# The opening of a hybrid layer: gate weights loaded behind the first weight tile, and the first projection ahead of the gate products

## What was changed

- The load of the gate weights is issued behind that of the first weight tile, no longer between x tiles 4 and 5. ScalarE's high part of them moves from behind tile 2 to behind tile 5, VectorE's low part from behind tile 3 to behind tile 6.
- GpSimd splits the first weight tile in four quarters, behind the `rstd` of tiles 5, 6, 7 and 8, where it made two halves behind 6 and 7.
- TensorE runs the 8 parts of the first projection piece behind the transposes of tiles 3, 4, 5 and 6, two each, where it ran three behind tile 6, three behind tile 7 and two behind tile 8. Half of the first gate piece goes behind tile 7 and half behind tile 8, where they stood behind 4 and 5.
- VectorE takes the low parts of tile 3 ahead of the scaling of tile 4.
- ScalarE takes the first projection piece from PSUM behind the high part of tile 7, and the first gate piece behind all tiles.

```diff
--- before.py
+++ after.py
@@ -263,7 +263,7 @@
             sp.wait_ge(w_low, n - 1)
         sp.dma_start(raw[n % 2][:, :, 0:src.shape[-1]], src).then_inc(raw_loaded[n % 2], 16)
 
-    LOW_PARTS = 4
+    LOW_PARTS, FIRST = 4, 4
 
     def project_part(pe, n, kind, early=0, met=None, quarters=None):
         idx, part = divmod(n, PARTS)
@@ -455,11 +455,11 @@
         load_x(1)
         for i in range(2, 5):
             load_x(i)
-        sp.dma_start(gate_raw[:, :, :], w_in_v[:, :, AB_COLS:AB_COLS + 2 * HEADS]).then_inc(gate_in, 16)
         load_x(5)
         for i in range(6, NC):
             load_x(i)
         load_tile(0, tile_cols("gd", GD_KINDS[0], 0))
+        sp.dma_start(gate_raw[:, :, :], w_in_v[:, :, AB_COLS:AB_COLS + 2 * HEADS]).then_inc(gate_in, 16)
         sp.wait_ge(cleared, 1)
         sp.dma_start(rows[0:48, :], conv_w.rearrange("l j (b c) -> (l j b) c", c=P)).then_inc(rows_in, 16)
         sp.dma_start(rows[56:64, :], lb_logits.rearrange("l (b c) -> (l b) c", c=P)).then_inc(rows_in, 16)
@@ -564,22 +564,22 @@
             pool.tensor_copy(mask_odd[:, :, GC - 1, :], flipped[:, 0:LEVELS, :])
             pool.tensor_copy(mask_diag[:, GC - 1, :], flip_diag)
 
-        def first_split(half):
-
-            ks = slice(half * KT // 2, (half + 1) * KT // 2)
-            if not half:
+        def first_split(part):
+
+            ks = slice(part * KT // FIRST, (part + 1) * KT // FIRST)
+            if not part:
                 pool.wait_ge(raw_loaded[1], 16)
             pool.tensor_copy(wh[0][:, ks, :], raw[1][:, ks, :]).then_inc(first_high, 1)
-            pool.wait_ge(first_high, half + 1)
+            pool.wait_ge(first_high, part + 1)
             pool.tensor_tensor(wl[0][:, ks, :], raw[1][:, ks, :], wh[0][:, ks, :].bitcast(F32), ALU.subtract
                                ).then_inc(first_low, 1)
 
         for i in range(NC):
             rstd_tile(i)
-            if i >= NC - 3 and i < NC - 1:
-                first_split(i - NC + 3)
+            if i >= NC - FIRST:
+                first_split(i - NC + FIRST)
         pool.sem_inc(w_high, 1)
-        pool.wait_ge(first_low, 2)
+        pool.wait_ge(first_low, FIRST)
         pool.sem_inc(w_low, 1)
         early_low(1)
         pool.memset(blk_inv[:, :], 0.0).then_inc(blk_set, 1)
@@ -652,12 +652,12 @@
                 high_part(i, half)
             if i + AHEAD < NC:
                 square_tile(i + AHEAD)
-            if i == 2:
+            if i == 5:
                 act.wait_ge(gate_in, 16)
                 act.copy(gate_h, gate_raw[:, :, :]).then_inc(gate_high, 1)
-            if i == 6:
-                take_gate(0)
-        take_gd_front(act, 0, split=False)
+            if i == 7:
+                take_gd_front(act, 0, split=False)
+        take_gate(0)
         early_high(1)
         take_gate(1)
         act.wait_ge(prm_in, 32)
@@ -764,11 +764,13 @@
         dve.wait_ge(nrow_in, 16)
         scale_tile(0)
         for i in range(NC):
-            if i + 1 < NC:
+            if i + 1 < NC and i != 3:
                 scale_tile(i + 1)
             for half in range(2):
                 low_part(i, half)
             if i == 3:
+                scale_tile(i + 1)
+            if i == 6:
                 dve.wait_ge(gate_high, 1)
                 dve.tensor_tensor(gate_l, gate_raw[:, :, :], gate_h.bitcast(F32), ALU.subtract).then_inc(gate_low, 1)
         lower_bounds()
@@ -852,8 +854,8 @@
                 t0, tw = PIECES[g]
                 if part == 0 and j == 0:
                     u_ready(t0 + tw)
-                if idx == 0 and part % (PARTS // 2) == 0:
-                    pe.wait_ge(first_low, 2 * part // PARTS + 1)
+                if idx == 0 and part % (PARTS // FIRST) == 0:
+                    pe.wait_ge(first_low, FIRST * part // PARTS + 1)
                 project_part(pe, n, "front", 1 if j else 0)
 
         def u_ready(t1):
@@ -881,6 +883,7 @@
         for half in range(2):
             pe.matmul(nrow[half][:, :], pick[:, :], nraw[:, 512 * half:512 * half + 512], start=True, stop=True
                       ).then_inc(nrow_all, 1)
+        EARLY = {3: range(0, 2), 4: range(2, 4), 5: range(4, 6), 6: range(6, PARTS)}
         for i in range(NC):
             w = rows_of(i)
             for half in range(2):
@@ -890,11 +893,10 @@
                     c0 = (4 * half + k) * P
                     last = pe.transpose(ap[:, k * P:k * P + w], xt[i][0:w, c0:c0 + P], ident[0:w, 0:w])
                 last.then_inc(done, 1)
-            if i in (4, 5):
-                gate_piece(0, range(4 * (i - 4), 4 * (i - 4) + 4))
-            if i in (6, 7):
-                project(range(3 * (i - 6), 3 * (i - 6) + 3))
-        project(range(6, PARTS))
+            if i in EARLY:
+                project(EARLY[i])
+            if i >= 7:
+                gate_piece(0, range(4 * (i - 7), 4 * (i - 7) + 4))
         gate_piece(1)
         pe.wait_ge(rows_in, 64)
         ap, done = take(pe, front, "rows")
```

## The computation

```python
D_MODEL = 1024; SEQ = 1024; N_META = 16
def hybrid_layer(h, norm_w, w_in, ...):
    u = rmsnorm(h, norm_w)                       # 1040 tokens (16 meta tokens first)
    proj = jnp.einsum('btd,dc->btc', u, w_in)    # 4*512 + 4*512 + 8 columns
    hg_q, hg_f, hg_i, hg_z, gd_qkv, gd_z, gd_a, gd_b = jnp.split(proj, cuts, axis=-1)
    ...
    qkv = jax.nn.silu(causal_conv(gd_qkv, conv_w))
    g = -jnp.exp(gdn_A_log) * jax.nn.softplus(gd_a + gdn_dt_bias)   # the gates
    beta = jax.nn.sigmoid(gd_b)
    ...                                          # two chunked recurrences
    return jnp.einsum('btc,cd->btd', y, w_out)
```

## The kernel as it stood

| | |
|---|---|
| time, median of 3 runs | 690.31 us (689.39 to 690.49) |
| time of the profiled execution | 691.43 us |
| span of its profile | 689.8 us |
| TensorE matmul busy | 671.6 us, 97% |
| VectorE / ScalarE / GpSimd busy | 406.0 / 324.2 / 364.8 us |
| TensorE waiting, span 0 to 103 us | 3.9 us for `norm_raw`, 1.6 us for the low part of the gate weights, 1.4 us for scaled x tiles |

### Profiler output for the unedited kernel

The page is one execution under the profiler, slowest core; times in us unless marked ns, Lnnn a source line. Parts: engine busy times, 40 slices in busy tenths (PEclk is TensorE's granted clock), DMA queues, the critical chain, the costliest instruction groups (busy, mean ns, idle before and its releaser), DMA issues. The chain is left out here.

```text
span 689.8 us, 13133 instructions
## 1 busy us (share of the span) xinstructions
PE 671.6 (97%) x4585; PEld 641.3 (93%) x4585; DVE 406.0 (59%) x983; ACT 324.2 (47%) x918; POOL 364.8 (53%) x575
## 2 busy tenths in 40 slices
PE   6999999999999999999999999999999999999995
PEld 4799999999999999989999999899999998888884
DVE  7736446278782372687833635878426157856266
ACT  6644441646654416456545254556452354242333
POOL 4446433358782343477824243778442558866324
PEclk9899999999999999999999999999999999999998
DMA  8735233321214347432648332013253324212014
GB/s 276 71 41 88 19 47 75 36 32 32 38 33 63 56 74 37 22 27 34 40 57 72 69 44 31 6 36 51 55 93 137 90 77 176 85 55 85 1 61 183
DMA packets 64005, 44.96 MB, mean 65 GB/s; under 512 B 17447, under 2 KB 59045, under 8 KB 63941
## 3 DMA queue, kind: packets, MB, share of 16 engines
q1 hardware_dynamic: 63764, 43.81, 36.0%
q10 hardware_dynamic: 176, 0.33, 0.1%
HBM read 35.88 MB, written 7.65 MB: 63 GB/s over the span
## 5 line engine op out<-in xcount | busy, mean ns | idle before, releaser
L283 PE MATMUL proj<-uTh,w_high 128*128 128x352 f32 (+4 forms) x768 | 262.3, 341 | 0.0
L283 PE MATMUL proj<-uTh,w_low 128*128 128x352 f32 (+4 forms) x768 | 245.9, 320 | 0.0
L283 PE MATMUL proj<-uTl,w_high 128*128 128x352 f32 (+4 forms) x768 | 245.5, 320 | 0.0
L283 PEld LDWEIGHTS proj<-uTh,w_high 128*128 128x128 f32 x768 | 145.2, 189 | 0.2
L283 PEld LDWEIGHTS proj<-uTl,w_high 128*128 128x128 f32 x768 | 145.2, 189 | 0.0
L283 PEld LDWEIGHTS proj<-uTh,w_low 128*128 128x128 f32 x768 | 144.4, 188 | 0.0
L326 POOL TENSOR_TENSOR w_low<-w_raw,w_high 128x256 fp32r<-128x256 f32 (+1 forms) x48 | 70.2, 1472 | 46.6 <-DVE decay L379 27.3
L1355 POOL TENSOR_TENSOR level_k<-hg_k,f_suffix 128x64 f32<-128x64 f32 (+1 forms) x144 | 62.1, 451 | 12.2 <-PE mix L1846 6.2
L1684 DVE SCALAR_TENSOR_TENSOR conv_out<-conv_in,hg_taps,conv_out 128x352 f32<-128x352 f32 (+2 forms) x81 | 57.9, 715 | 0.0
L1365 POOL TENSOR_TENSOR f_suffix<-f_suffix,f_prefix 128x192 f32<-128x192 f32 (+2 forms) x84 | 47.9, 570 | 18.8 <-DVE f_prefix L1629 4.8
L194 POOL TENSOR_SCALAR gd_ss<-gd_ss 128x3 f32<-128x3 f32 (+1 forms) x28 | 7.2, 258 | 69.1 <-ACT gd_sq L2088 38.5
(11 more groups left out here) (333 smaller groups left out, 1417.0 us busy)
## 6 DMA issues: line engine op xcount, KB each, us to landing
w_raw<-in_w_in SPq DMA_DIRECT2D x32, 512.0 KB, 8.5
x_tile<-in_x SPq DMA_DIRECT2D x8, 512.0 KB, 8.8
w_raw<-y_scratch SPq DMA_DIRECT2D x8, 384.0 KB, 4.1
decay<-gamma_scratch SPq DMA_DIRECT2D x4, 576.0 KB, 3.8
landing<-in_w_out SPq DMA_DIRECT2D x4, 512.0 KB, 7.7
landing<-in_x SPq DMA_DIRECT2D x3, 512.0 KB, 7.5
out_y<-landing SPq DMA_DIRECT2D x3, 512.0 KB, 2.6
y_scratch<-gd_y SPq DMA_DIRECT2D x6, 192.0 KB, 1.9
```

Source lines behind the costliest of these rows:

```text
L283: last = pe.matmul(acc[:, 0:tw], w[j % 2][:, k, :], u[:, k, t0:t0 + tw], start=(k == 0 and i == 0), stop=(k == KT - 1 and i == 2))
```

## On the chip

The edit cost 1.0% of the run time.

The changed kernel takes 696.67 us (median of 4 runs, 696.23 to 698.18) against 690.09 us before (median of 4): slower by 1.0%, ratio 1.0101 with a 95% interval of 1.0088 to 1.0114. That is past the upper end of the forecast range.

A forecast was written before the change was run, and what follows sets the result against it. TensorE was taken as the bound from the start of its unbroken work; 2.1 us for resuming later, 1.0 for tile 4's transposes and 1.0 for quarter waits, about 4 together, gave 694.2 us, range 691.8 to 695.8.

The forecast's parts named there:

- What bounds the opening: At the opening TensorE is the bound engine once it has work; when its unbroken work begins sets the time.
- The later resumption: TensorE, held for the first weight tile and its first quarter's split, resumes at 20.2 us, 2.1 us later than before.
- Tile 4 behind the wait: Tile 4's transposes on TensorE, formerly done before 18.05 us, now stand behind the weights: +0.7 to 1.3 us.
- The waits for the quarters: TensorE's projection stalls twice for weight quarters 2 and 3, 1.2 us each, less cold time moved in: +1.0 to 2.4.
- The gate load: Taking the 32 KB gate load from ahead of the first weight tile brings the weights about 1.0 us sooner, at 19.1.
- The earlier differences of tile 3 buy nothing: VectorE's low parts of tile 3, moved earlier, end before 20 us and so gain nothing.

## Review

### Why the prediction had the sign right and the size wrong

**The main cause.** The forecast was 694.2 us, range 691.8 to 695.8, and the changed kernel took 696.67. It is 6.6 us slower than the one before (690.09) because TensorE, which runs in order, was put behind the landing and splitting of the whole first weight tile, with tile 4's transposes behind that wait. It stands still from about 14 to 20.71 us and resumes 2.66 us later than the kernel before began its gate products (18.05 us). Tile 4's transposes add 1.56 us, and two waits for later quarters of the weights follow from tile 4's lateness; they show as 1.30 and 0.50 us of idle time and, with what a shorter stretch at half clock gives back, add 1.43. With tile 4 transposed ahead of the wait and the weights loaded as four quarters, the kernel took 690.82 us, a ratio to the kernel before of 1.0020 in place of 1.0101. With the old order of gate products and projection, and the gate load in its old place, it took 690.93 us, ratio 1.0019.

**The step that failed: the sizes of the terms.** In kind each of the three costs was forecast. The sum was 2.1 us for the later resumption, 1.0 for tile 4's transposes and 1.0 net for the waits, 4.1 together; the traces have 2.66, 1.56 and 1.43, together 5.65. The term of tile 4 is the plainest miss: it was put at 0.7 to 1.3 us, and at half clock it is 1.56.

**What bounds the opening: right.** The prediction said that the start of TensorE's unbroken work sets the time. Up to a transpose ahead of which all kernels have done the same work on TensorE, the changed kernel takes 38.93 us and the one before 33.28; from there to the end of the span the two take 656.3 and 656.5 us, and the whole spans differ by 5.4.

**The later resumption: right in kind, 2.66 us and not 2.1.** The weights landed at 19.36 us where 19.1 was reckoned, less of a difference than three profiles with that order of loads show among themselves (18.53, 19.02 and 19.36), and the first quarter took 1.35 us to TensorE's start, not 1.1. Of those 0.25 us, 0.17 are that half the size isn't half the time: a copy of 512 elements a partition took 0.61 us and one of 256 took 0.40, not 0.31; the subtraction went from 1.28 to 0.72, not 0.64. Splitting finer pays a part of the cost again in each piece: two copies of 256 take 0.80 us where one of 512 takes 0.61.

**Tile 4 behind the wait: right in kind, 1.56 us and not 1.0.** At half clock its eight transposes hold TensorE from 22.61 to 24.17 us. The price should have been taken at half clock outright, as the forecast itself had the engine at half clock to 24 us before and idle for longer now. The trace of the kernel before had that price, in tile 5's transposes, which hold TensorE from 20.36 to 21.92 us:

```profile
20.36 1.91 PE L891 MATMUL mix<-ident,x_tile 128*128 128x128 f32 x8
21.92 0.64 PE L873 MATMUL mix<-uTh,gate_split 128*16 128x352 f32 x1
```

**The waits for the quarters: foreseen, 1.43 us against 1.0 net.** They were put at 1.2 us each, 2.4 together, less 1.4 for time at half clock that moves into them. From start to start of TensorE's work they cost 1.55 and 0.74, together 2.29, and about 0.9 came back. So the gross was near and the discount too large; 1.0 was the low end of the term's own 1.0 to 2.4. That they hang on tile 4 was right too: transposing tile 4 first took both away without moving a quarter, and loading the weights in four left them at 1.29 and 0.48.

**The gate load: right, as far as single profiles tell.** About 1.0 us sooner was forecast for the weights; three profiles with the load ahead had them at 19.91 us on average, three with it behind at 18.97. With the gate load alone put back the kernel took 697.25 us, about 1.0 more by the ratios, whose intervals overlap. The wait of 4 us and more for the tile, though, is not bandwidth: from 16 to 20 us the DMA engines were busy 46% and moved 37 GB/s. With the tile loaded as four quarters, a semaphore for each, the split of the first quarter began at 15.57 us. The Trainium skill, DMA: Bandwidth & Descriptors, "Why a DMA increments its semaphore by 16 and not by 1", says that each engine taking part counts up only behind its own data, so that the full count means the slowest has finished. This trace is in line with it: GpSimd, which waits for the tile's full count, went on at 19.36 us, some 4 us after the traffic had fallen to 102 GB/s (15 to 16 us). Which engine was last it doesn't show.

**"The earlier differences of tile 3 buy nothing": true, but incomplete.** In the changed kernel they are hidden behind the weights. With the old order of TensorE back they stood ahead of tile 4's scaling; TensorE then waited 3.71 us for it and began the gate products at 19.06 us instead of 18.05, and a loss of 1.3 us remained. TensorE had no wait for a quarter of the weights there, so the late start is VectorE's order. That it makes up the 1.3 us isn't shown, as both traces reach the same point of the work at about the same time (33.22 and 33.28 us). With tile 4 ahead and four loads 1.4 us remained, of which some 0.8 lie behind the opening, in two new waits of TensorE for VectorE between 100 and 200 us (0.6 and 0.3 us); what brings those on stays open.

**The anchor and the range.** The rows of before came from an execution of 691.43 us, and the sum was added to a median of about 690 (690.31 of three runs at the time, 690.09 of four). The terms in the two traces make 5.65 us, the medians differ by 6.58. So the sum of 4.1 was short by 1.55 us in its terms and by 0.93 in what the traces don't contain. The likely reason for the latter is that the opening in the trace of before is about 1 us longer than in an ordinary execution; with one trace of that kernel it isn't shown, nor where in the opening it lies. The range allowed for 5.7 us, about the upper ends of its terms (2.1 + 1.3 + 2.4), so the 5.65 of the traces lies inside it, and the 0.93 are what carried the time past its end.

### What to carry to other kernels

Before putting an in-order engine behind a load, list what stands behind it in its queue and who feeds on that: here one x tile behind the wait cost 1.56 us by itself and two waits (1.30 and 0.50 us) through another engine's loop. Where the work that fills a wait needs less data than the work that replaces it, the order is worth more than the bytes taken out of the way: moving a 32 KB load brought the weights about 0.9 us sooner, and putting the old order and the load back together won 5.7 us. And if a wait on a whole tile must stand, loading it in pieces that can be used alone, with a semaphore for each, is the cheap cure: it won 3.7 us here, as the first quarter could be split 3.8 us before the whole tile (15.57 and 19.36 us). When reading terms from one trace, compare the time of that execution with the median first.

### What the runs showed of the hardware

The length of the half-clock stretch differed between kernels. Behind the resumption it lasted about 6 us before the change (18.05 to 24) and 5.3 us in the changed kernel (20.71 to 26). With the second to fourth quarter ahead of tiles 7 and 8 it ended between 22.27 and 23.74 us, at most 3.4 us behind the resumption at 20.37; TensorE's timeline of that run:

```profile
21.39 0.49 PE L283 MATMUL proj<-uTh,w_high 128*128 128x352 f32 x1
21.68 0.49 PE L283 MATMUL proj<-uTl,w_high 128*128 128x352 f32 x1
...
24.32 0.32 PE L283 MATMUL proj<-uTh,w_high 128*128 128x352 f32 x1
24.48 0.32 PE L283 MATMUL proj<-uTl,w_high 128*128 128x352 f32 x1
```

Starts 0.29 us apart turn to 0.16 us apart. Yet the same run's busy times by stretch have the granted clock at 1.00 all through (the third number from the end):

```profile
21.00:22.00 1.00, 1.00 (x6) 1.00 (x5) 0.00 (x0) 0.00 (x0) 0.92 (x3) 1.00 1.01 53
```

So a granted clock of 1.00 in one profile doesn't prove full speed; the distance between equal matmuls does. The Trainium skill, TensorE: Matmul & The Clock Gate, "Seeing it yourself", warns that the records of the clock gate have been seen to be unreliable and should be cross-checked; this trace agrees, with 0.29 us between starts under a clock given as full. By that cross-check the changed kernel's own record holds: 0.50 beside starts 0.29 us apart.
